# Attention logits and outputs of a head pair on two parts of TensorE's rows and columns

## The diff under test

The keys of both heads now lie in `kT`, each on its own 64 partitions with no zeros, and the logits of a block are two products, each on 64 of TensorE's rows and into a bank of its own (3 and 4). The values lie in `vr` without zeros, and the outputs are four products, each of 64 of TensorE's columns, into the upper or the lower 64 partitions of the output tile; the order goes from head to head. The sample group's outputs are done likewise, and its logits on the new keys take two products in place of four. Both banks of logits are now used by every block, so a block's logits wait for VectorE's read of the block just before. The clearing of `kz`, `vz` and the cached values' tiles on GpSimd is gone, ScalarE alone reads the keys out, VectorE reads the values out in one copy for two, and each sequence's cached values arrive in one transfer for two.

```diff
--- before.py
+++ after.py
@@ -145,8 +145,8 @@
         qT = at(KB(40), [8, TR], BF16)
         aT = at(KB(58), [8, TR], BF16)
 
-        kz = at(KB(76), [2, 2, EXT], BF16)
-        vz = at(KB(86), [10, 2, 2 * 128], BF16).rearrange("p t i (u c) -> p t i u c", u=2)
+        kT = at(KB(76), [2, EXT], BF16)
+        vr = at(KB(86), [10, 2, 128], BF16)
         bias_p = at(KB(96), [16, 256], F32)
         qbd = at(KB(112), [NSEQ, 2, 128], BF16)
 
@@ -198,8 +198,8 @@
 
         NVB = 10
         ckb = [at(W0 + q // 4 * 8192 + 6144 + q % 4 * 512, [256], BF16) for q in range(NSEQ)]
-        vsb = [at(W0 + (4 + i // 2) * 8192 + 6144 + i % 2 * 1024, [2, 2, 128], BF16) for i in range(4)]
-        vsb += [at(KB(96) + i * 1024, [2, 2, 128], BF16) for i in range(6)]
+        vsb = [at(W0 + (4 + i // 2) * 8192 + 6144 + i % 2 * 512, [2, 128], BF16) for i in range(4)]
+        vsb += [at(KB(96) + i * 512, [2, 128], BF16) for i in range(6)]
         kts = [at(KB(102) + i * 512, [2, 128], BF16) for i in range(2)]
         sbq = at(KB(103), [136], F32)
 
...
@@ -330,7 +330,7 @@
         for i in range(-1, 10):
             for kind, n in HEAD[i]:
                 head_bank[kind, n] = 4 + len(head_read) % 4
-                head_read.append({"b": [(b_cp, n + 1)], "v": [(v_v, n + 1)], "k": [(a_k, n + 1), (v_k, n + 1)]}[kind])
+                head_read.append({"b": [(b_cp, n + 1)], "v": [(v_v, n + 1)], "k": [(a_k, n + 1)]}[kind])
 
 
 
@@ -463,18 +463,12 @@
                 if q >= NVB:
 
                     e.wait_ge(sp_b, q - NVB + 5)
-                for u in range(2):
-                    e.dma_start(out=vsb[q % NVB][:, :, u, u * 64:(u + 1) * 64],
-                                in_=cv[q].rearrange("p (i u d) -> p i u d", i=2, u=2)[:, :, u, :]).then_inc(ld_v[q % NVB], 16)
+                e.dma_start(out=vsb[q % NVB].rearrange("p i c -> p (i c)"), in_=cv[q]).then_inc(ld_v[q % NVB], 16)
 
             e.memset(ones[0:1], 1.0).then_inc(g_one, 1)
             load(W_V, w_in, 0, KC, V0, 256)
             e.memset(lt_h[0:33].bitcast(F32), 0.0).then_inc(g_lt, 1)
             e.memset(lt_l[0:33].bitcast(F32), 0.0).then_inc(g_lt, 1)
-
-            e.wait_ge(v_setup, 23)
-            e.memset(vz.rearrange("p t i u c -> p (t i u c)").bitcast(F32), 0.0).then_inc(g_z, 1)
-            e.memset(kz.rearrange("p i u t -> p (i u t)").bitcast(F32), 0.0).then_inc(g_z, 1)
             e.wait_ge(x_in[3], 16)
             load(W_K, w_in, 0, KC, K0, 256)
 
@@ -496,18 +490,12 @@
             for q in range(NSEQ):
                 cache_keys(q)
             conv_load(2)
-            for i in range(4):
-                e.memset(vsb[i].rearrange("p i u c -> p (i u c)"), 0.0).then_inc(g_z, 1)
-            e.wait_ge(g_z, 12)
             for q in range(4):
                 cache_values(q)
             conv_load(3)
             conv_load(4)
 
             e.wait_ge(v_t, 32)
-            for i in range(4, NVB):
-                e.memset(vsb[i].rearrange("p i u c -> p (i u c)"), 0.0).then_inc(g_z, 1)
-            e.wait_ge(g_z, 8 + NVB)
             for q in range(4, NVB):
                 cache_values(q)
             conv_load(5)
@@ -706,17 +694,18 @@
                 if s == 0:
                     e.wait_ge(v_setup, 26)
                     e.wait_ge(a_k, 6)
-                    e.wait_ge(v_k, 6)
                     e.wait_ge(v_z, 1)
-                if s >= 2:
-                    e.wait_ge(v_t, s - 1)
-                bk = bank(3 + s % 2).rearrange("p (u k) -> p u k", u=2)
-
-                ins = e.matmul(bk[:, :, 1:256], lhsT=qT[:, m, blk * 128:(blk + 1) * 128], rhs=kz[:, i, :, blk * 128 + 1:blk * 128 + 256],
-                               start=True, stop=(blk > 0))
+                if s >= 1:
+                    e.wait_ge(v_t, s)
+
+
+                for u in range(2):
+                    ps = slice(u * 64, (u + 1) * 64)
+                    ins = e.matmul(bank(3 + u)[:, 1:256], lhsT=qT[ps, m, blk * 128:(blk + 1) * 128],
+                                   rhs=kT[ps, i, blk * 128 + 1:blk * 128 + 256], start=True, stop=(blk > 0))
                 if blk == 0:
                     for u in range(2):
-                        ins = e.matmul(bk[:, u, 1:128], lhsT=ident_b, rhs=hm_b[:, 0:127], start=False, stop=(u == 1))
+                        ins = e.matmul(bank(3 + u)[:, 1:128], lhsT=ident_b, rhs=hm_b[:, 0:127], start=False, stop=True)
                 ins.then_inc(p_l, 1)
 
             def turn(s):
@@ -739,9 +728,12 @@
                 for b2 in range(2):
                     m, blk, i = att_pair(2 * q + b2)
                     c0 = (q % 2) * 256 + b2 * 128
-                    for n, (u, kk) in enumerate(((0, 0), (0, 1), (1, 0), (1, 1))):
-                        ins = e.matmul(bank(6)[:, c0:c0 + 128], lhsT=vz[:, blk + kk, i, u, :], rhs=pts[:, b2, u, kk, :],
-                                       start=(n == 0), stop=(n == 3))
+
+                    for kk in range(2):
+                        for u in range(2):
+                            ps = slice(u * 64, (u + 1) * 64)
+                            ins = e.matmul(bank(6)[ps, c0:c0 + 128], lhsT=vr[:, blk + kk, i, ps], rhs=pts[:, b2, u, kk, :],
+                                           start=(kk == 0), stop=(kk == 1))
                 ins.then_inc(p_o, 1)
 
             def sample(v):
@@ -750,7 +742,7 @@
                 if v == 0:
                     e.wait_ge(v_z, 2)
                     e.wait_ge(a_q, 32)
-                    e.wait_ge(g_z, 8 + NVB)
+                    e.wait_ge(g_z, 6)
                     e.wait_ge(ld_k, 16 * NSEQ)
                 q = v - 4
                 if 0 <= q:
@@ -762,12 +754,13 @@
                 if v >= 5:
                     e.wait_ge(sv_o, v - 4)
                 if 0 <= q:
-                    e.wait_ge(ld_v[q % NVB], 32 * (q // NVB + 1))
+                    e.wait_ge(ld_v[q % NVB], 16 * (q // NVB + 1))
                     for i in range(2):
-                        for u in range(2):
-                            o = bank(7)[:, 392 + i * 32:424 + i * 32]
-                            e.matmul(o, lhsT=vsb[q % NVB][:, i, u, :], rhs=q_cv(ptq[:, 0:128])[:, 4 * i:4 * i + 4, u, :], start=(u == 0), stop=False)
-                            ins = e.matmul(o, lhsT=vz[:, 9, i, u, :], rhs=q_cv(ptq[:, 128:256])[:, 4 * i:4 * i + 4, u, :], start=False, stop=(u == 1))
+                        for kk, vals in enumerate((vsb[q % NVB], vr[:, 9])):
+                            for u in range(2):
+                                ps = slice(u * 64, (u + 1) * 64)
+                                ins = e.matmul(bank(7)[ps, 392 + i * 32:424 + i * 32], lhsT=vals[:, i, ps],
+                                               rhs=q_cv(ptq[:, kk * 128:(kk + 1) * 128])[:, 4 * i:4 * i + 4, u, :], start=(kk == 0), stop=(kk == 1))
                 q = v - 3
                 if 0 <= q < NSEQ:
                     e.wait_ge(sv_n, 2 * q + 2)
@@ -778,9 +771,8 @@
                     for i in range(2):
                         ins = e.matmul(bank(7)[:, 257:384], lhsT=qbd[:, q, i, :], rhs=kts[q % 2][:, i, 1:128], start=(i == 0), stop=(i == 1))
                     for i in range(2):
-                        for u in range(2):
-                            ins = e.matmul(bank(7)[:, 384:392], lhsT=qbd[:, q, i, :], rhs=kz[:, i, u, 1152 + q * 8:1160 + q * 8],
-                                           start=(i + u == 0), stop=(i + u == 2))
+                        ins = e.matmul(bank(7)[:, 384:392], lhsT=qbd[:, q, i, :], rhs=kT[:, i, 1152 + q * 8:1160 + q * 8],
+                                       start=(i == 0), stop=(i == 1))
                 q = v
                 if q < NSEQ:
                     for i in range(2):
@@ -953,10 +945,8 @@
             def head_read_out(kind, n):
                 if kind == "k":
                     e0, ne = E3[n // 2]
-                    if n == 0:
-                        e.wait_ge(g_z, 2)
                     e.wait_ge(p_k, n + 1)
-                    e.activation(out=kz[0:64, n % 2, 0, e0:e0 + ne], in_=bank(head_bank["k", n])[0:64, 0:ne], func=AF.Identity).then_inc(a_k, 1)
+                    e.activation(out=kT[:, n % 2, e0:e0 + ne], in_=bank(head_bank["k", n])[:, 0:ne], func=AF.Identity).then_inc(a_k, 1)
                 elif kind == "v" and n >= 8:
 
                     e.wait_ge(n_xb, 10)
@@ -1040,7 +1030,7 @@
                 e.wait_ge(sv_m, q + 1)
                 e.activation(out=sbq, in_=sbq, func=AF.Exp, bias=stat[:, 44:45], accum_out=stat[:, 45:46]).then_inc(sa_e, 1)
 
-            e.wait_ge(g_z, 3)
+            e.wait_ge(g_z, 1)
             for g in range(3):
                 queries(0, g)
             e.wait_ge(c_wcv, 48)
@@ -1217,24 +1207,13 @@
                     else:
                         bias_sample()
                     return
-                bk = bank(head_bank[kind, n])
                 if kind == "k":
-                    e0, ne = E3[n // 2]
-                    if n == 0:
-                        e.wait_ge(g_z, 2)
```

(19 more changed lines are left out.)

## The computation

```python
D_MODEL = 2048; HEAD_DIM = 64; N_HEADS = 16; N_KV_HEADS = 4; WINDOW = 128; D_FF = 5632
...
def window_attend(q, k, v, dist, valid, rel_bias, sinks):
    s = jnp.einsum('...qhgd,...shd->...hgqs', q, k).astype(jnp.float32) * (HEAD_DIM ** -0.5)
    bias = rel_bias.astype(jnp.float32)[t5_bucket(dist)]
    ...
    s = jnp.where(valid, s + bias, -jnp.inf)
    m = jnp.maximum(jnp.max(s, axis=-1, keepdims=True), sink)
    p = jnp.exp(s - m)
    p = p / (jnp.sum(p, axis=-1, keepdims=True) + jnp.exp(sink - m))
    return jnp.einsum('...hgqs,...shd->...qhgd', p.astype(v.dtype), v)
...
def decoder_layer(...):
    z = rms_norm(x, g_mix) @ w_in      # [B | C | h | q | k | v | gate_conv | gate_attn]
    y_conv = (b_gate * short_conv(c_gate * h_conv)) @ w_conv_out
    y_attn = attn(q, k, v) @ w_attn_out
    h = x + (sigmoid(gate_c) * y_conv + sigmoid(gate_a) * y_attn) @ w_o
    hn = rms_norm(h, g_ffn)
    return h + (jax.nn.silu(hn @ w_gate) * (hn @ w_up)) @ w_down
```

## Where the time went without the edit

| | |
|---|---|
| time, median of 3 runs | 1962.41 us (1961.78 to 1962.81) |
| profiled execution, its own time | 1960.3 us |
| span of its slowest core (all: 1948.7 to 1958.8) | 1958.8 us |
| granted TensorE clock, mean of each core | 0.996 to 0.999 |
| PE busy | 1917.4 us, 98% |
| PEld busy | 1009.6 us, 52% |
| DVE busy | 735.5 us, 38% |
| ACT busy | 372.3 us, 19% |
| POOL busy | 175.6 us, 9% |

### One profiled run, no edit

How to read it: one execution, slowest core, us unless ns; L and a number is a source line. 1 busy time by engine, 2 the same in 40 slices (tenths; PEclk the granted TensorE clock), 3 DMA queues, 4 the chain that set the end, 5 groups by cost and what they waited for, 6 DMA issues and landing times.

```text
span 1958.8 us, 31599 instructions; the slowest of 8 cores (1948.7 to 1958.8 us)
## 1 busy us (share of the span) xinstructions
PE 1917.4 (98%) x12330; PEld 1009.6 (52%) x12528; DVE 735.5 (38%) x1423; ACT 372.3 (19%) x871; POOL 175.6 (9%) x201
## 2 busy tenths in 40 slices
PE   7899999999999999999999999999999999999998
PEld 6655565555555555445554545454545454544443
DVE  4446788622222222135105151515151424233236
ACT  3455455411111111123100000010000000000023
POOL 1221320100000010000010000000000000001000
PEclk9999999999999999999999999999999999999999
DMA  7994534555555584927184454535353544636224
GB/s 177 186 157 51 74 43 65 65 69 65 65 65 65 65 108 65 264 38 98 32 125 70 65 73 57 87 43 86 44 86 47 83 64 66 81 50 88 49 64 166
DMA packets 210171, 162.17 MB, mean 83 GB/s; under 512 B 15525, under 2 KB 194407, under 8 KB 206249
## 3 DMA queue, kind: packets, MB, share of 16 engines
q0 software_dynamic: 200448, 123.74, 47.0%
q1 hardware_dynamic: 9578, 36.39, 6.0%
HBM read 273.75 MB, written 14.03 MB: 147 GB/s over the span
## 4 chain that ended last, share of the span: by engine, by line
PE 94%; DMA 4%; issue 1%; ACT 1%; DVE 0%; DVEq 0%; SPq 0%; ACTq 0%; POOL 0%; POOLq 0%
PE psum L561 79%; PE psum L658 11%; DMA arena<-w_o 2%; DMA arena<-w_in 2%; DMA arena<-x_ext 1%; PE psum L743 1%; PE psum L732 1%; PE psum L715 1%; PE psum L870 0%; PE psum L631 0%; ACT arena L1031 0%; DVE arena L1499 0%; ACT arena L943 0%; PE psum L787 0%; PE psum L769 0%
## 5 line engine op out<-in xcount | busy, mean ns | idle before, releaser
L561 PE MATMUL psum<-arena 128*128 128x512 bf16 (+3 forms) x9584 | 1601.5, 327 | 18.0 <-ACT arena L949 6.7
L561 PEld LDWEIGHTS psum<-arena 128*128 128x128 bf16 x9744 | 823.6, 98 | 789.7 <-issue 12.4
L1464 DVE TENSOR_TENSOR arena<-arena,psum 128x512 bf16<-128x512 f32 (+1 forms) x132 | 73.2, 555 | 601.9 <-PE psum L561 601.9
L1474 DVE TENSOR_TENSOR arena<-arena,psum 128x512 f32<-128x512 f32 x360 | 246.4, 688 | 74.8 <-PE psum L561 73.9
L1108 ACT ACTIVATE arena<-psum 128x512 f32<-128x512 f32 (+1 forms) x132 | 64.9, 491 | 885.6 <-PE psum L561 885.6
L658 PE MATMUL psum<-arena 128*128 128x512 bf16 x986 | 230.2, 379 | 2.1 <-issue 0.2
L658 PEld LDWEIGHTS psum<-arena 128*128 128x128 bf16 x1024 | 95.8, 98 | 97.3
L1398 DVE TENSOR_TENSOR arena<-arena,psum 128x512 f32<-128x512 f32 (+1 forms) x48 | 26.6, 554 | 251.9 <-PE psum L561 251.9
L1076 ACT ACTIVATE arena<-psum 128x512 f32<-128x512 f32 (+1 forms) x96 | 47.2, 491 | 322.0 <-PE psum L561 321.3
L452 POOL DMA_DIRECT2D arena<-w_g x22 | 25.2, 1148 | 705.3 <-PE psum L561 705.3
L452 POOL DMA_DIRECT2D arena<-w_in x38 | 39.5, 1045 | 523.7 <-PE psum L561 333.6
(11 more groups left out here) (141 smaller groups left out, 720.1 us busy)
## 6 DMA issues: line engine op xcount, KB each, us to landing
arena<-w_in POOLq DMA_DIRECT2D x22, 1024.0 KB, 15.5
arena<-w_g POOLq DMA_DIRECT2D x22, 1024.0 KB, 10.2
arena<-w_u POOLq DMA_DIRECT2D x22, 1024.0 KB, 14.5
arena<-w_d POOLq DMA_DIRECT2D x22, 1024.0 KB, 8.0
arena<-x_ext SPq DMA_DIRECT2D x19, 1024.0 KB, 14.5
arena<-w_in POOLq DMA_DIRECT2D x16, 768.0 KB, 10.6
arena<-w_o POOLq DMA_DIRECT2D x8, 1024.0 KB, 31.4
y<-arena SPq DMA_DIRECT2D x8, 1024.0 KB, 3.9
```

The lines of the kernel that those rows point to most:

```text
L561: ins = e.matmul(out, lhsT=l, rhs=r, start=(k == 0), stop=(k == last))
L1464: e.tensor_tensor(out=guT[j % 2][:, mi, r0:r0 + w], in0=sgl[it % NSG][:, 0:w], in1=bank((gate_bank[it] + 1) % 8)[:, 0:w], op=ALU.mult).the ...
L1474: e.tensor_tensor(out=hs, in0=hs, in1=bank(down_bank[g]), op=ALU.add).then_inc(v_dn, 1)
```

## Timing with the edit

New time over old: 1.0034, so close to no change.

The changed kernel is slower: 1969.48 us (median of seven runs) against 1962.29 us, ratio 1.0034 with a 95% interval of 1.0023 to 1.0045, that is 6.7 us (4.5 to 8.8). The profiled execution took 1968.1 us, with spans of 1955.5 to 1966.5 us on the cores and granted clocks of 0.996 to 0.998, against 0.996 to 0.999 before.

A forecast was written before the change was run, and what follows sets the result against it. TensorE was taken to bound the kernel where the change acts; -16 us saved plus 13 us for shape changes gave -3 us, taken as -5 us since some trips may hide behind weight loads: 1957 us, range 1946 to 1977 us.

The forecast's parts named there:

- TensorE bounds this stage: Where the change acts, the chain is 94% matmuls, so only TensorE's own time on the attention products can be saved.
- the two halves run at the same time: Logit and output products on two halves of the array overlap, so each halves: 0.22 and 0.45 us before.
- 7 and 7 were predicted: Savings in the attention: 64 x 0.11 = 7 us for the logits and 32 x 0.22 = 7 us for the outputs.
- the price of a round trip: Changing the array's shape into parts and back in the attention: 0.11 us each, 116 times, 13 us given back.
- 16 us saved: Best total saving: 7 us logits, 7 us outputs, 1 us sample group, 1 us head stage.
- the predicted 116: Number of shape round trips around logit pairs, output groups and sample steps: about 64 + 32 + 20.
- The 1 us that was promised for the head of the kernel: Removed clearing and copies of the head stage, mostly off the chain, were given a saving of 1 us.
- the rows of the head stage: Products of 33 rows beside full transposes, read as 0.07 us and 0.04 us more than a step.
- The strongest case against: Each shape change empties the pipeline: 0.16 us each way, 37 us less 16 saved, about 1983 us; slower overall had 0.33.

## Looking back

### Why the prediction was wrong

The forecast was 1957 us, 5 us faster; the kernel became 6.7 us slower. The main cause: each change of the shape in which TensorE's array works (whole, in halves of its rows, or in halves of its columns) costs about 0.095 us, some 0.20 us for a round trip, and the change makes 104 such trips in the loop with the attention. Of them 64 are for the logits, each saving only 0.107 us of columns, and the loop grew from 314.3 to 320.4 us. With the logits alone put back to products over the full height of the array, with their banks and their wait, it took 314.9 us. At a change the first weight load of the new shape starts together with its product, where it used to run 0.2 us ahead, under the products before it (106.87 us for both, where it was 105.85 and 106.06 us).

- That TensorE bounds this stage and that only its own time counts was right. It stayed 94% of the chain, and GpSimd's 23 us and VectorE's 7 us of saved work changed nothing at the end.
- That the two halves run at the same time was right, and so was the size of what this saves. Two halves of 255 columns start 3 ns apart, and making each pair twice added 6.4 us, 0.10 us a pair, where one full product of 510 columns takes 0.216. The eight output halves' inner steps fell from 391 to 195 ns. That is 6.8 us for the logits and 6.2 us for the outputs, where 7 and 7 were predicted. The Trainium skill, TensorEngine Tiling (Array Packing), Key Properties, says that different tiles can execute loads and products in parallel; the trace agrees, with the 3 ns between starts.
- The step that failed is the price of a round trip, taken as 0.11 us, so 13 us given back against 16 us saved. It measured 0.096 us on the way in and 0.103 us on the way out for a block of logits, 0.093 and 0.096 us for a group of outputs, and 0.22 to 0.23 us in the feed-forward part, where one added round trip in each of 264 groups cost 60 us. From the starts of all products in the loop (core 6 of both kernels), 6.8 + 6.2 us of columns were saved on logits and outputs and 1.8 us in the sample group, 14.8 us in all, and 20.9 us were given back: -14.8 + 20.9 = +6.1 us. There are 104 visits and not the predicted 116, because only 16 sample steps have outputs and 8 of these follow a group of outputs in the same shape; 20.9 us are 0.20 us for each. The 1 us that was promised for the head of the kernel did not show.
- The price was misread from the rows of the head stage, where transposes over the full height stand beside products of 33 rows. The last of a group of transposes starts at the group's start plus its length less the duration of one transpose. The prediction used 0.219 us, the duration later in the kernel. The view of that line shows 0.314 us for this stretch, then the whole kernel's:

```profile
L631 PE MATMUL psum<-arena x32: 289/314/314, 20.4 to 27.4; 128*128 128x128 bf16 x32
```

```profile
L631 PE MATMUL psum<-arena x160: 219/219/314, 20.4 to 79.2; 128*128 128x128 bf16 x160
```

  The transposes step by 0.107 us there, and by 0.056 us with 0.219 us of duration at 41 us. At 57 us, in a stretch with a granted clock of 0.51, they last 0.314 us and step by 0.107 us again. So the head stage ran at the lower of TensorE's two clock levels (128 columns in 0.107 us are 1.2 GHz), although the profile's granted clock reads 1.00 from 20 to 28 us. With 0.314 us the last transpose starts at 25.78 + 1.89 - 0.31 = 27.36 us. The product of 33 rows follows at 27.60, 0.24 us later where a step was 0.107: 0.14 us for that change, not 0.04. With the 0.07 us of the other direction the round trip is 0.21 us, and the sum would have been -16 + 116 x 0.21 = +8 us, 1971 us. That it comes so near the measured 0.20 us is luck in part, for it is the price of another pair of shapes at half the pace.
- The kernel before held a nearer row, at the full clock: eight products on 32 rows just ahead of the loop.

```profile
92.76 0.60 PE L561 MATMUL psum<-arena 128*128 128x256 bf16 x4
93.29 0.68 PE L639 MATMUL psum<-arena 32*128 32x32 f32 x8
```

  The last product of 256 columns starts at 92.76 + 0.60 - 0.27 = 93.09 us and the first one on 32 rows 0.20 us later, where a step was 0.109: 0.09 us for the way in. By the starts on core 6 the way out costs 0.091 us more than a step. A round trip of 0.185 us would have given -16 + 116 x 0.185 = +5 us.
- The strongest case against was that each change empties the pipeline, 0.16 us each way and 1983 us. The direction was right and the size too large: the loss per change is 0.09 to 0.12 us. The Trainium skill, same section, says that changing the mode drains TensorE; the trace agrees that every change costs, but not that the pipeline runs empty: the first logits' half starts 0.312 us after the start of a product that lasts 0.379 us (ends of products are modelled in the profile). The size is near the 0.092 to 0.110 us of one weight load, and the loads do start with their products. That the load is the loss isn't shown, and its length speaks against a simple sum: the way in costs 0.096 us with the logits' loads of 0.092 us and 0.093 us with the outputs' loads of 0.109 us. What the engine does in this time stays open.
- The nearer wait, for VectorE's read of the block just before, and the read across two banks cost nothing. With these alone and full-height products the loop took 314.3 us and the kernel 1963.83 us, ratio 1.0004 (0.9994 to 1.0014), and TensorE never waited for VectorE.
- A half product as such is not dear either. With all 16 products of each gate and up group in halves of the columns, the part behind the loop grew by 4.7 us for 4224 pairs, against 60 us for 264 pairs that each went in and out.

### What to carry to other kernels

Working in parts of the array pays for the columns it saves only beyond the price of going in and out, here 0.19 to 0.23 us at the full clock, which is about a full product of 512 columns (0.216 us); a visit must save more than that. So gather the products of one shape into one visit, or keep a whole stage in the parts, and don't thread single small ones between full-size ones. When a step is to be read out of merged rows, take the duration of one instruction from the same stretch, not from another one with another clock, and prefer rows at the clock at which the change will run.

### What the runs showed of the hardware that was not expected

The way out of the parts is not always the same: 0.093 to 0.096 us more than the step without it where several pairs ran (four pairs of output halves, two pairs of logit halves, whole groups in halves), but 0.103 us behind a single pair of logit halves and 0.120 us behind a single pair in the gate and up groups, whether of 512 or of 128 columns. The cause of that wasn't tried. The step behind the way out is 10 ns longer too, 66 ns where 56 are usual for 128 columns and 226 where 216 are usual for 512.

Products on few rows already carry such a price without any part of the array being asked for: those of 32 rows 0.094 us in and 0.091 us out at the full clock, those of 33 rows beside full transposes 0.14 us in and 0.07 us out at half the pace. And products on 64 columns, 4224 pairs in a row, kept the step of full ones, although their weight loads, 0.106 to 0.110 us each, are longer than the full ones' 0.095 to 0.098.
